# First weights as plain fp32 transfers, cast on the chip, with the first projections' feature blocks outermost

**Profile.** How to read it: one execution, slowest core, us unless ns; L and a number is a source line. 1 busy time by engine, 2 the same in 40 slices (tenths; PEclk the granted TensorE clock), 3 DMA queues, 4 the chain that set the end, 5 groups by cost and what they waited for, 6 DMA issues and landing times.

```text
span 1129.4 us, 22498 instructions; the slowest of 8 cores (1109.9 to 1129.4 us)
## 1 busy us (share of the span) xinstructions
PE 952.0 (84%) x8048; PEld 492.7 (44%) x8048; DVE 516.0 (46%) x910; ACT 577.2 (51%) x887; POOL 85.7 (8%) x130
## 2 busy tenths in 40 slices
PE   0279999897999878683689996899799989899997
PEld 0234444554555334341245543445444545445453
DVE  2024334323455785542355554666521535253447
ACT  2146566543434365874267764778635443516130
POOL 4000000000101111002001020000000000000001
PEclk9999999998989999996799998999989999999999
DMA  9969896599865475339979969563275031230203
GB/s 200 179 124 222 219 186 126 135 275 264 241 228 167 128 162 132 129 81 217 218 205 194 198 133 226 173 221 118 76 218 99 36 115 74 76 126 25 93 20 131
DMA packets 97833, 174.79 MB, mean 155 GB/s; under 512 B 19448, under 2 KB 65672, under 8 KB 96320
## 3 DMA queue, kind: packets, MB, share of 16 engines
q1 hardware_dynamic: 46096, 111.37, 32.6%
q0 software_dynamic: 51632, 62.00, 29.0%
HBM read 152.04 MB, written 52.46 MB: 181 GB/s over the span
## 4 chain that ended last, share of the span: by engine, by line
PE 66%; DMA 14%; ACT 7%; DVE 5%; issue 5%; SPq 1%; another core or an unknown queue 1%; POOL 0%; DVEq 0%; ACTq 0%; POOLq 0%
PE psd L1037 13%; PE psd L1027 12%; PE psb L1142 7%; PE psd L1208 7%; PE psd L1178 7%; PE psd L1094 4%; PE psd L1113 4%; DMA W0B<-w_ada 4%; PE psd L1167 3%; PE psb L972 2%; DMA WAR<-sW 2%; DMA YR<-sY 2%; DMA KV<-ebias 2%; DMA XY<-xs 2%; PE psd L1195 1%
## 5 line engine op out<-in xcount | busy, mean ns | idle before, releaser
L1381 ACT ACTIVATE PT<-psd 128x768 bf16<-128x768 f32 (+1 forms) x236 | 178.3, 774 | 94.9 <-PE psd L1094 92.7
L1027 PE MATMUL psd<-HT,W0B 128*128 128x512 bf16 (+2 forms) x672 | 151.3, 372 | 2.2 <-DVE KV L1564 1.2
L1037 PE MATMUL psd<-WAR,HT 128*128 128x512 bf16 x400 | 89.4, 385 | 12.4 <-DMA WAR<-w_in 11.9
L1027 PEld LDWEIGHTS psd<-HT,W0B 128*128 128x128 bf16 x672 | 62.8, 101 | 67.2 <-issue 10.2
L1208 PE MATMUL psd<-WO,ZGA 128*128 128x512 bf16 x384 | 84.8, 379 | 0.0
L1552 DVE SCALAR_TENSOR_TENSOR QKT<-psd,PRM,TMP 128x512 bf16<-128x512 f32 (+2 forms) x56 | 39.9, 713 | 82.2 <-ACT TMP L1329 82.2
L1142 PE MATMUL psb<-W0B,ZGA 128*128 128x512 bf16 x200 | 62.7, 401 | 17.5 <-DVE XY L1677 8.2
L1094 PE MATMUL psd<-W0B,KW 64*128 64x128 bf16 x792 | 52.7, 226 | 23.2 <-DMA W0B<-sQ 17.7
L1037 PE MATMUL psd<-W0B,HT 128*128 128x512 bf16 x280 | 67.2, 392 | 2.8 <-DVE KV L1564 2.8
L1318 ACT ACTIVATE SQ<-psd 128x512 bf16<-128x512 f32 (+2 forms) x56 | 31.3, 559 | 70.5 <-PE psd L1027 68.3
L1037 PEld LDWEIGHTS psd<-WAR,HT 128*128 128x128 bf16 x400 | 39.1, 99 | 62.5 <-issue 18.0
(11 more groups left out here) (169 smaller groups left out, 1601.8 us busy)
## 6 DMA issues: line engine op xcount, KB each, us to landing
WAR<-sW SPq DMA_DIRECT2D x34, 480.0 KB, 8.1
sY<-XY SPq DMA_DIRECT2D x25, 512.0 KB, 3.0
REG<-xs SPq DMA_DIRECT2D x19, 512.0 KB, 8.3
XY<-xs SPq DMA_DIRECT2D x17, 512.0 KB, 5.5
YR<-sY SPq DMA_DIRECT2D x16, 512.0 KB, 6.4
KV<-ebias SPq DMA_DIRECT2D x8, 832.0 KB, 6.0
REG<-w_ada POOLq DMA_DIRECT2D x12, 512.0 KB, 9.6
ys<-YR POOLq DMA_DIRECT2D x12, 512.0 KB, 2.9
```

The costliest lines, as they stand in the source:

```text
L1027: mm = pe.matmul(ps[:, :N], lhsT=w[:, k, col:col + 128], rhs=hT[:, k, :N], start=(k == 0), stop=(k == 7))
L1037: mm = pe.matmul(ps[:, :], lhsT=hT[:, k, jj * 128:(jj + 1) * 128], rhs=w[:, k, col:col + 512], start=(k == 0), stop=(k == 7))
L1381: act.activation(out=pt[:, :, 3 * gi:3 * gi + k, :].rearrange("p h a b -> p h (a b)"), in_=bank_s.tile(*lab)[:, :, :k * 128], func=AF.Exp) ...
```

**Old kernel.**

| | us |
|---|---|
| three timed runs | 1130.9, 1135.98, 1192.0; median 1135.98 |
| span of the profiled execution on its slowest core (core 1) | 1129.4 |
| spans of the eight cores in it | 1109.9 to 1129.4 |
| TensorE busy (matmul) in the span | 952.0 (84%) |
| VectorE, ScalarE, GpSimd busy | 516.0, 577.2, 85.7 |
| chain that ended last: TensorE | 66% |
| chain that ended last: transfers | 14% |

**Reference program.**

```python
def ada_modulate(x, cond, norm_g, w_ada, b_ada):
    m = jax.nn.silu(cond) @ w_ada + b_ada
    shift, scale, gate = jnp.split(m, 3, axis=-1)
    h = rms_norm(x, norm_g) * (1.0 + scale[:, None, :]) + shift[:, None, :]
    return h, gate[:, None, :]

def even_projections(h, w_in, q_norm, k_norm):
    a, b, ga, q, k, v, gb = jnp.split(h @ w_in, SPLITS_EVEN, axis=-1)   # 7 x 512 columns
    ...

def conformer_conv(a, b, conv_w, conv_b, ln_g, ln_b):
    u = a * jax.nn.sigmoid(b)
    ...
```

**Change tried.** The eight MB of scale and shift columns and the four MB of U columns now come as plain fp32 transfers over SyncE's queue, in blocks of two feature blocks of 128 (1 MB each), into two staging buffers FA and FB: scale, shift, then U into FA again once VectorE has cast the scale block that lay there. VectorE casts scale, shift and U to bf16. The ga columns come in two blocks of 1 MB into FB and are cast by GpSimd. The second supertile's x tiles stand behind U in SyncE's program and ahead of GA. The modulation matmuls do scale first. The U matmuls of the first three tiles run with the feature blocks outermost: six banks of PSUM stay open, and each block of weights is used for all of them when it has been cast.

```diff
--- before.py
+++ after.py
@@ -443,7 +443,6 @@
 
     ea = ExitStack()
     W0B = sb(ea, "W0B", [8, 2048], BF16)
-    WA = [W0B[:, 2 * i:2 * i + 2, :].rearrange("p a b -> p (a b)").rearrange("p (k n) -> p k n", k=8) for i in range(4)]
     SCB = sb(ea, "SCB", [16, 128], BF16)
     WAQ = [sb(ea, f"WAQ{i}", [8, 128], BF16) for i in range(2)]
     HT1 = sb(ea, "HT1", [8, 512], BF16)
@@ -457,6 +456,16 @@
     VST = [sb(ea, f"VST{i}", [4, 8, 65], BF16) for i in range(2)]
     GBT = [sb(ea, f"GBT{i}", [4, 4, 128], BF16) for i in range(2)]
     ea.close()
+
+
+    e0 = ExitStack()
+    FA = sb(e0, "FA", [8, 1024])
+    sb(e0, "GAP0", [8736])
+    FB = sb(e0, "FB", [8, 1024])
+    FG = FB[:, 0:4, :].rearrange("p a b -> p (a b)").rearrange("p (k n) -> p k n", k=8)
+    e0.close()
+    WSC = G[:].rearrange("p a b -> p (a b)").bitcast(BF16).rearrange("p (k n) -> p k n", k=8)
+    WSH = ZGA[:].rearrange("p a b -> p (a b)")[:, 0:8192].rearrange("p (k n) -> p k n", k=8)
 
 
     WAR1 = [REG[:, i * 2048:(i + 1) * 2048].rearrange("p (k n) -> p k n", k=8) for i in range(3)]
@@ -521,8 +530,8 @@
 
     sm_in, id_in, bd_in, bg_in, cw_in, cwh_done, cw_out, zu_out = (
         sem(n) for n in ("sm_in", "id_in", "bd_in", "bg_in", "cw_in", "cwh_done", "cw_out", "zu_out"))
-    wa_in = sems("wa_in", 4)
-    w0_in = sems("w0_in", 3)
+    fa_in, fb_in = sems("fa_in", 4), sems("fb_in", 4)
+    wsc_done, wsh_done, w0u_done, w0g_done = (sem(n) for n in ("wsc_done", "wsh_done", "w0u_done", "w0g_done"))
     w0b_in = sem("w0b_in")
     tc_done, set_done, sc_done, mod0_mm, mod0_done = (sem(n) for n in ("tc_done", "set_done", "sc_done", "mod0_mm", "mod0_done"))
     phase_a_dve = sem("phase_a_dve")
@@ -661,7 +670,18 @@
         sp.dma_start(out=SM[:], in_=smallp).then_inc(*sm_in.landed("SM"))
         for jj in range(4):
             sp.dma_start(out=X_[jj], in_=x_src(0, jj)).then_inc(*x_in[jj].landed(0, jj))
+        for c in range(4):
+            sp.dma_start(out=FA[:, 2 * c:2 * c + 2, :], in_=wav[0][:, 2 * c:2 * c + 2, 1024:2048]).then_inc(*fa_in[c].landed("scale", c))
+        for c in range(4):
+            sp.dma_start(out=FB[:, 2 * c:2 * c + 2, :], in_=wav[0][:, 2 * c:2 * c + 2, 0:1024]).then_inc(*fb_in[c].landed("shift", c))
+        for c in range(4):
+            sp.wait_ge(*wsc_done.of(c))
+            sp.dma_start(out=FA[:, 2 * c:2 * c + 2, :], in_=w0v[:, 2 * c:2 * c + 2, 0:1024]).then_inc(*fa_in[c].landed("U", c))
         for lab in ORDA:
+            if lab == ("HS", 0):
+                for c in range(2):
+                    sp.wait_ge(*wsh_done.of(3))
+                    sp.dma_start(out=FG[:, 4 * c:4 * c + 4, :], in_=w0v[:, 4 * c:4 * c + 4, 1024:1536]).then_inc(*fb_in[c].landed("GA", c))
             if lab[0] == "NX":
                 _, s, jj = lab
                 if s + 1 < len(STA) and jj < len(STA[s + 1][1]):
@@ -775,10 +795,6 @@
 
     def pool_program(pool):
         pool.dma_start(out=IDB[:], in_=ident).then_inc(*id_in.landed("ID"))
-        for g in range(4):
-            pool.dma_start(out=WA[g], in_=wav[0][:, :, g * 512:(g + 1) * 512]).then_inc(*wa_in[g].landed(g))
-        for g in range(3):
-            pool.dma_start(out=W0A[:, :, g * 512:(g + 1) * 512], in_=w0v[:, :, g * 512:(g + 1) * 512]).then_inc(*w0_in[g].landed(g))
         pool.dma_start(out=BDB[:], in_=bdiag).then_inc(*bd_in.landed("BD"))
         pool.dma_start(out=CWB, in_=convw).then_inc(*cw_in.landed("CW"))
 
@@ -791,6 +807,9 @@
         for b in range(4):
             r = UPR + b * PITCH + 256
             pool.dma_start(out=sU[r:r + 54, :], in_=ZERO[0:54, :]).then_inc(*zu_out.landed("z", b))
+        for c in range(2):
+            pool.wait_ge(*fb_in[c].of("GA", c))
+            pool.tensor_copy(out=W0A[:, 4 * c:4 * c + 4, 1024:1536], in_=FG[:, 4 * c:4 * c + 4, :]).then_inc(*w0g_done.up(c))
         pool.wait_ge(*cwh_done.of("CWH"))
         pool.dma_start(out=sW, in_=CWB).then_inc(*cw_out.landed("CW"))
         for lab in ORDA:
@@ -917,12 +936,12 @@
             mm.then_inc(*ct_mm.up(s, pr))
 
         pe.wait_ge(*sc_done.of("SCH"))
-        for g in range(4):
-            pe.wait_ge(*wa_in[g].of(g))
-            for blk in range(4):
-                o = PSF[5][:, (g * 4 + blk) * 2:(g * 4 + blk) * 2 + 2]
+        for base, w, done in ((8, WSC, wsc_done), (0, WSH, wsh_done)):
+            pe.wait_ge(*done.of(3))
+            for blk in range(8):
+                o = PSF[5][:, (base + blk) * 2:(base + blk) * 2 + 2]
                 for k in range(8):
-                    mm = pe.matmul(o, lhsT=WA[g][:, k, blk * 128:(blk + 1) * 128], rhs=SCH[:, 2 * k:2 * k + 2],
+                    mm = pe.matmul(o, lhsT=w[:, k, blk * 128:(blk + 1) * 128], rhs=SCH[:, 2 * k:2 * k + 2],
                                    start=(k == 0), stop=(k == 7))
         mm.then_inc(*mod0_mm.up("mod0"))
         pe.wait_ge(*id_in.of("ID"))
@@ -993,13 +1012,22 @@
             ci, tiles = STA[s]
             hT = HT[s % 2] if kind in ("U", "GA") else HT[POS[s] % 2]
             if kind == "U" and lab[2] == 0:
-                if s == 0:
-                    pe.wait_ge(*w0_in[0].of(0))
-                    pe.wait_ge(*w0_in[1].of(1))
                 pe.wait_ge(*h_lo.of(s, 2))
                 pe.wait_ge(*h_hi.of(s, 3))
+            if kind == "U" and s == 0 and lab[2] < 3:
+                if lab[2] == 0:
+                    open_u = [(name, jj, col, bank_a.take(name, 0, jj)) for jj in range(3) for name, col in (("UA", 0), ("UB", 512))]
+                    for c in range(4):
+                        pe.wait_ge(*w0u_done.of(c))
+                        for name, jj, col, ps in open_u:
+                            for k in range(2 * c, 2 * c + 2):
+                                mm = pe.matmul(ps[:, :], lhsT=hT[:, k, jj * 128:(jj + 1) * 128], rhs=W0A[:, k, col:col + 512],
+                                               start=(k == 0), stop=(k == 7))
+                            if c == 3:
+                                mm.then_inc(*mm_a.up(name, 0, jj))
+                continue
             if kind == "GA" and s == 0 and lab[2] == 0:
-                pe.wait_ge(*w0_in[2].of(2))
+                pe.wait_ge(*w0g_done.of(1))
             if kind == "GB" and lab[2] == 0:
                 if POS[s] == 0:
                     pe.wait_ge(*w0b_in.total())
@@ -1442,6 +1470,10 @@
         dve.tensor_copy(out=SCB[:], in_=SC[:].unsqueeze(2).to_broadcast([128, 16, 128]))
         dve.tensor_copy(out=SCH[:, 0:16], in_=SC[:]).then_inc(*sc_done.up("SCH"))
 
+        for c in range(4):
+            dve.wait_ge(*fa_in[c].of("scale", c))
+            dve.tensor_copy(out=WSC[:, 2 * c:2 * c + 2, :], in_=FA[:, 2 * c:2 * c + 2, :]).then_inc(*wsc_done.up(c))
+
         def modulation(l, done):
             ng = NG0 if l == 0 else NG1
             mv = MOD[:, l, :].rearrange("p (a b) -> p a b", b=2)
@@ -1477,16 +1509,23 @@
                 dve.tensor_scalar(out=XNA[:, jj, :], in0=X_[jj], scalar1=RS0[:, tg:tg + 1], scalar2=None, op0=ALU.mult
                                   ).then_inc(*xn_done.up(s, jj))
                 if s == 0 and jj == 3:
+                    for c in range(4):
+                        dve.wait_ge(*fb_in[c].of("shift", c))
+                        dve.tensor_copy(out=WSH[:, 2 * c:2 * c + 2, :], in_=FB[:, 2 * c:2 * c + 2, :]).then_inc(*wsh_done.up(c))
                     dve.wait_ge(*mod0_mm.of("mod0"))
                     dve.tensor_tensor(out=MOD[:, 0, :].rearrange("p (a b) -> p a b", b=2),
                                       in0=PSF[5][:, 0:32].rearrange("p (a b) -> p a b", b=2),
                                       in1=SM[:, BA0:BA0 + 16].unsqueeze(2).to_broadcast([128, 16, 2]), op=ALU.add
                                       ).then_inc(*mod0_done.up("mod"))
                     modulation(0, mod0_done)
-                    for i in range(2):
-                        a = dve.memset(VST[i][:, :, :, 64:65], 1.0)
-                    a.then_inc(*set_done.up("VST"))
                     dve.wait_ge(*mod0_done.of("mod0"))
+            elif kind == "HS" and lab[1] == 0:
+                for c in range(4):
+                    dve.wait_ge(*fa_in[c].of("U", c))
+                    dve.tensor_copy(out=W0A[:, 2 * c:2 * c + 2, 0:1024], in_=FA[:, 2 * c:2 * c + 2, :]).then_inc(*w0u_done.up(c))
+                for i in range(2):
+                    a = dve.memset(VST[i][:, :, :, 64:65], 1.0)
+                a.then_inc(*set_done.up("VST"))
             elif kind == "NT" and lab[2] % 2 == 1:
                 _, s, pr = lab
                 ci, tiles = STA[s]
```

**Forecast.** Transfers were taken to bound the opening, with TensorE leading the chain afterwards. Cheaper bytes and better order, less a wait for GA's weights and cast, start GA near 69 us instead of 79, 10 us earlier: likeliest 1126 us, range 1114 to 1138.

**After the run.** New time over old: 0.9933, so faster.

| | before | after |
|---|---|---|
| median | 1134.88 us | 1125.96 us |
| lowest | 1130.9 us | 1121.99 us |
| ratio of time, 95% interval | | 0.9933, 0.9915 to 0.9951 |
| profiled execution: span of the slowest core | 1129.4 us (core 1) | 1126.9 us (core 6) |
| VectorE, GpSimd busy there | 516.0, 85.7 us | 530.1, 83.1 us |

The account below looks back on a forecast made before the run.

Parts of the forecast that it names:

- order and cheaper bytes: Opening's weight transfers: plain queue's bytes cost about a seventh less, and second supertile's x (2.1 MB) queues behind U.
- Transfers bound the opening, and TensorE's chain carries the gain to the end: Opening: TensorE waits for weights, then leads the chain; whatever moves GA's start from 79.03 us moves the end by as much.
- A byte costs a seventh less over the plain queue: Opening's queues, 0 to 75 us: casting queue delivered 261 GB/s of source, plain queue 304.
- The cast moves from the transfers to VectorE and GpSimd: Opening's weights: bytes read stay the same, VectorE and GpSimd cast instead; 2048 columns took VectorE 1.23 us.
- x moves behind U, and that helps: Opening's load order: the second supertile's x, 2.1 MB, queues behind U and lands at 58 us.
- The last shift block near 37 us, HT at 47, the last U block at 51: Opening's landings: 14.8 MB or 49 us up to the last U block; modulation ready at 42 us.
- Three tiles done at 56 to 57 us, the fourth at 61.5: First supertile's U: three tiles' matmuls run as blocks arrive, the last 12 (2.6 us) after 53 us.
- The fourth tile waits about 1 us for a bank: First supertile's U: six banks fill together, so the fourth tile waits for a tanh and its table load (1.28 us).
- GA's weights at 65 to 66 us and a cast of 3 us, so GA at 69: Start of gate projections: waits for weights and a GpSimd cast estimated from VectorE's; near 69 us instead of 79.
- The strongest way to slower: Opening: plain transfers reach only 261 GB/s, GA lands at 75, casts take 10 us, GA starts at 85; time 1142 us.

**Why the prediction was right.**

The gain comes from the order in which bytes reach the core. The second supertile's x (2.1 MB; a supertile is four tiles of tokens) and the store of the first one's normalised input HT (1.05 MB) no longer pass through the DMA engines ahead of the projection weights. The old kernel with nothing changed but a wait that held these two back until the U weights (columns a and b of w_in) had landed gained 8.6 us (ratio 0.9924, 0.9894 to 0.9953); the whole change gained 7.6 us (0.9933, 0.9915 to 0.9951). Holding the store alone gained 3.2 us (0.7 to 5.7) and brought U, the first projection's matmuls, 4.3 us forward; holding both brought it 10.4 us forward, so the larger part is the x. That the two queues share the engines is also what the Trainium skill states, in "DMA: Bandwidth & Descriptors", section "Issuing engines are not separate DMA queues": transfers started by different engines run on the same 16 DMA engines and interleave. The trace agrees: from 52 to 63 us, before, the store's packets on the plain queue made a share of 35.4%, beside 77.8% of the casting queue, while TensorE waited for weights of the casting one.

The prediction gave 1126 us with a range of 1114 to 1138, and 1125.96 was measured. That it came so close is in part luck. The gain that it forecast was 10 us, from a median of 1135.98 us before; the ratio gives 7.6. Of its two reasons for the gain, order and cheaper bytes, the second was false. And two errors in the start of GA (the projection of the columns ga) cancelled. Step by step:

- **Transfers bound the opening, and TensorE's chain carries the gain to the end: right.** GA starts 9.60 us earlier on the mean of the cores, the second supertile (its first U matmul) 9.45, and the time's gain is 7.6 us with an interval up to 9.6. The other runs that moved the second supertile by 8.9, 6.4, 5.3, 4.3 and 2.0 us moved the time by 8.6, 8.1, 5.3, 3.2 and 1.2; the 8.1 has an interval of 4.8 to 11.3.
- **A byte costs a seventh less over the plain queue (304 against 261 GB/s of source): wrong.** Where one queue has the engines to itself, the casting one moves 323 to 342 GB/s of source and the plain one 317 to 342. The 261 came from dividing bytes by the queue's share of the engines' time, and that share is not time: the casting queue's reads 114.5% where it is alone (46 to 52 us, before, at 327 GB/s), and from 20 to 31 us, before, the two queues' shares were 65.1% and 43.3%, together 108%. With the change's own blocks and matmul order the casting queue had GA started at 66.79 us and the plain transfers with their casts at 69.03.
- **The cast moves from the transfers to VectorE and GpSimd: right, but it costs where it cost nothing before.** Against the change with its weights cast by the casting queue, U starts 2.3 us later (51.26 against 48.92), about two casts of 1.23 us: one ahead of the shift matmuls, one ahead of U.
- **x moves behind U, and that helps: right, but only half told.** The store of HT moved behind the weights as well, and the prediction did not see it, though in the trace of before it runs inside the wait for the U weights.
- **The last shift block near 37 us, HT at 47, the last U block at 51: each 3 to 4 us early.** Measured were 40.97, 49.8 and 54.58 us. The sum took 304 GB/s from the second microsecond on; 14.8 MB by 54.58 us, less 2 us of start, are 282. A term that it left out is the small tables, which now go at the start beside the first weights. With the weights on the casting queue, the tables behind them let U start at 45.72 us, the tables ahead of them at 48.92; the change itself was not run with the tables behind.
- **Three tiles done at 56 to 57 us, the fourth at 61.5: mis-sized by 6.7 us.** The fourth tile ended at 68.2 us. U began at 51.06 us, 4 us after the forecast HT, about 1 us of it for the cast of the first U block behind HT on VectorE. From there TensorE was never short of blocks, so the matmuls did not keep step with the landing: it had 48 to do and needed 12.30 us for them, the first of them at half pace.
- **The fourth tile waits about 1 us for a bank: right.** It waited 1.25 us.
- **GA's weights at 65 to 66 us and a cast of 3 us, so GA at 69: right in the sum, by luck.** The last block landed at 66.71 us, about 1 us late, and GpSimd's cast took 1.89 us, 1.1 us less. As the fourth tile ended at 68.2 and the cast at 68.6, the mis-sized U path stayed 0.4 us short of mattering on the slowest core.
- **The strongest way to slower, plain transfers at 261 GB/s and two GpSimd casts of 10 us together: did not happen.** The casts took 1.89 us each.

What the three parts are worth, by the start of the second supertile: holding x and the store in the old kernel wins 8.9 us (87.93 to 79.06). The plain transfers with their casts, in the change with its matmuls tile by tile again, lose 2.4 us of it (81.50). The feature blocks outermost win 3.0 us back (78.48). The last two nearly cancel, so the change ends where its order alone would have ended. In the time these two parts are not shown: the change has a ratio of 0.9933 with the feature blocks outermost and of 0.9929 without.

What stays open is how far the casting queue would go with the new matmul order and a better place for the stores: the run that tried it started GA 2.2 us earlier than the change and then lost it to a store that it had pushed back itself, 6.10 us of wait on VectorE. And no run put x and the store ahead of the weights again in the changed kernel; that they would cost the plain queue what they cost the casting one is argued from the equal rates.

**What to carry to other kernels.**

When TensorE waits for a weight, list every transfer that is in flight ahead of it, on all queues and stores included, and ask which of them is needed later: holding back 3 MB with one wait gave here 8.6 us, and a rebuilt loading scheme 7.6, the same within their intervals. A queue's share of the engines' time is no measure of time: the casting queue read 116.9% in a stretch that it had to itself. Find a stretch where no other queue runs, and divide bytes by its length, before calling one kind of transfer faster. A cast on another engine counts as well when a matmul waits for it: two of 1.23 us on VectorE are about the 2.3 us that the plain transfers lost at U. And a transfer that is held back holds whatever stands behind it in the same program, which may be a store that frees a buffer: that cost one run 6.10 us of wait on VectorE.

**What the runs showed of the hardware that was not expected.**

A transfer that casts fp32 to bf16 cost its source bytes and no more: 323 to 342 GB/s of source, written at half that, beside 317 to 342 for a plain copy. The same cast of 128x2048 elements took 1.23 us on VectorE and 1.89 us on GpSimd.

The first matmuls after a wait ran at half pace. After the change the weight loads of U stand 0.43 us apart until 54.43 us, as they did before it from 63.11 to 66.94 us:

```profile
52.29 0.15 PEld L1024 LDWEIGHTS psd<-WAR,HT 128*128 128x128 bf16 x1 [0.28 <-issue]
52.72 0.15 PEld L1024 LDWEIGHTS psd<-WAR,HT 128*128 128x128 bf16 x1 [0.28 <-issue]
```

Later 64 matmuls of the same size take 13.97 us, 0.22 us each. TensorE had only transposes and 2-column matmuls behind it, with waits of 2.39 and 0.89 us between. The granted clock reads 1.00 in that stretch (the table by stretches: PE busy, PEld, DVE, ACT, POOL, granted clock, DMA share, GB/s), so here the pace has to be read from the spacing:

```profile
51.00:56.00 5.00, 4.94 (x15) 1.90 (x16) 3.50 (x4) 0.00 (x0) 0.00 (x0) 1.00 1.00 317
```

The two spacings, 0.43 and 0.22 us, are those that the Trainium skill gives in "TensorE: Matmul & The Clock Gate", section "Wait — 56ns, not 53.3ns?", for 512 columns at 1.2 and at 2.4 GHz (426.7 and 215.7 ns); the trace agrees.
